# A hybrid decoder layer on eight cores: pooling order, chunk steps, gates, state casts and the output stage rebuilt

**Profile.** The page is one execution under the profiler, slowest core; times in us unless marked ns, Lnnn a source line. Parts: engine busy times, 40 slices in busy tenths (PEclk is TensorE's granted clock), DMA queues, the critical chain, the costliest instruction groups (busy, mean ns, idle before and its releaser), DMA issues.

```text
span 870.4 us, 15520 instructions; the slowest of 8 cores (858.5 to 870.4 us)
## 1 busy us (share of the span) xinstructions
PE 743.8 (85%) x4528; PEld 385.5 (44%) x4528; DVE 434.5 (50%) x1009; ACT 300.3 (35%) x637; POOL 120.1 (14%) x255
## 2 busy tenths in 40 slices
PE   1998899999899999989999889999768778778763
PEld 1644444545345555545554545555323333333321
DVE  2855355264625665546655556544533454353542
ACT  3643323333225444444444444444321221211111
POOL 2520000000001221111221121110111011011120
PEclk9999899999999999999999999999878988898998
DMA  8994030133053235327252573422557222433484
GB/s 214 266 190 86 3 59 2 26 51 67 19 101 70 73 76 130 88 41 168 73 122 86 74 102 118 107 65 64 119 95 223 73 96 74 146 88 106 122 49 169
DMA packets 51889, 84.81 MB, mean 97 GB/s; under 512 B 5190, under 2 KB 40130, under 8 KB 51794
## 3 DMA queue, kind: packets, MB, share of 16 engines
q1 hardware_dynamic: 46338, 64.41, 27.6%
q0 software_dynamic: 5472, 19.42, 14.9%
HBM read 75.83 MB, written 27.85 MB: 119 GB/s over the span
## 4 chain that ended last, share of the span: by engine, by line
PE 57%; DVE 21%; issue 10%; DMA 8%; ACT 2%; DVEq 1%; POOL 1%; SPq 0%; ACTq 0%; POOLq 0%
PE ps L656 33%; PE ps L1228 10%; DVE reg_a L1134 4%; DVE reg_a L1097 4%; DMA yT<-xp 3%; DVE yT L1199 3%; DMA xnT<-xp 3%; DVE stt L1149 2%; PE ps L941 2%; PE ps L676 2%; DVE xnT L1262 2%; PE ps L1076 2%; PE ps L960 2%; DVE xnT L1244 2%; PE ps L992 2%
## 5 line engine op out<-in xcount | busy, mean ns | idle before, releaser
L656 PE MATMUL ps<-xnT,wslot 128*128 128x512 bf16 (+2 forms) x1920 | 392.1, 353 | 9.1 <-ACT reg_a L772 4.9
L656 PEld LDWEIGHTS ps<-xnT,wslot 128*128 128x128 bf16 x1920 | 169.0, 99 | 177.7 <-issue 23.7
L1228 PE MATMUL ps<-wslot,yT 128*128 128x512 bf16 x544 | 146.6, 426 | 50.6 <-DVE yT L1199 23.6
L1149 DVE BATCH_NORM_STATS2 stt<-ps 128x6 f32<-128x256 f32 x68 | 29.3, 431 | 175.2 <-PE ps L1076 175.2
L1228 PEld LDWEIGHTS ps<-wslot,yT 128*128 128x128 bf16 x544 | 55.4, 107 | 130.2 <-issue 89.1
L1167 POOL TENSOR_TENSOR stt<-stt,mhalf 128x1 f32<-128x1 f32 x68 | 37.3, 549 | 468.8 <-DVE stt L1160 468.8
L1184 ACT ACTIVATE reg_a<-ps,stt 128x256 bf16<-128x256 f32 x68 | 38.2, 563 | 111.3 <-POOL stt L1169 111.3
L871 DVE SCALAR_TENSOR_TENSOR yT<-ps,cst,yT 128x512 bf16<-128x512 f32 (+1 forms) x40 | 26.5, 670 | 64.4 <-ACT yT L781 59.7
L1007 DVE SCALAR_TENSOR_TENSOR reg_a<-ps,EX,cst 128x128 bf16<-128x128 f32 x68 | 23.9, 351 | 66.1 <-PE ps L992 53.3
L960 PE MATMUL ps<-wslot,xnT 128*128 128x256 bf16 (+1 forms) x432 | 56.0, 273 | 0.4
L982 ACT ACTIVATE reg_a<-ps,EX 128x256 bf16<-128x256 bf16 (+1 forms) x68 | 32.0, 471 | 50.4 <-PE ps L964 50.4
(11 more groups left out here) (165 smaller groups left out, 798.7 us busy)
## 6 DMA issues: line engine op xcount, KB each, us to landing
reg_a<-sC SPq DMA_DIRECT2D x64, 256.0 KB, 3.6
C_sample<-reg_a SPq DMA_DIRECT2D x64, 256.0 KB, 2.7
wslot<-wi POOLq DMA_DIRECT2D x28, 512.0 KB, 9.9
yT<-xp SPq DMA_DIRECT2D x16, 512.0 KB, 12.4
xnT<-xp SPq DMA_DIRECT2D x16, 512.0 KB, 10.5
y_prompt<-xnT SPq DMA_DIRECT2D x16, 512.0 KB, 5.5
wslot<-wo POOLq DMA_DIRECT2D x8, 512.0 KB, 9.9
C_prompt<-reg_a SPq DMA_DIRECT2D x4, 256.0 KB, 8.9
```

The source lines that it names most:

```text
L656: ins = pe.matmul(out=ps[:, bank, 0:n], lhsT=wt[:, k, f0:f0 + 128], rhs=xnT[:, k, c0:c0 + n], start=(k == 0), stop=(k == 7))
L1149: dve.bn_stats(out=s[:, 0:6], in_=ps[:, bank, 0:256]).then_inc(*tick("dve_st", i, 0))
L1228: ins = pe.matmul(out=ps[:, bank, :], lhsT=yT[:, ic, c0:c0 + 128], rhs=wt[:, o0:o0 + 512], start=(ic == 0), stop=(ic == 15))
```

**Old kernel.**

| what | value |
|---|---|
| device time, three runs | 863.03, 864.59, 875.38 us; median 864.59 |
| span of the profiled execution (its own time), the slowest core (5) | 870.4 us |
| spans of the eight cores | 858.5 to 870.4 us |
| PE busy | 743.8 us, 85% of the span |
| DVE busy | 434.5 us, 50% |
| ACT busy | 300.3 us, 35% |
| POOL busy | 120.1 us, 14% |
| DMA | 84.81 MB, a mean of 97 GB/s |
| granted PE clock, mean of the profiled core | 0.953 |

**Reference program.**

```python
xn = rms_norm(h, norm_w)
proj = xn @ w_in                                   # 1024 -> 7176 columns
u_a, z_a, q, k, v, o, z_b, i_pre, f_pre = split(proj)
pooled, pool_rows = causal_multiscale_pool(u_a, pool_prev, pos0)   # windows 2/4/8/16, mean minus the token
mixed = einsum('btgc,gcd->btgd', pooled, w_pool)   # 4 groups of 256 channels
y_a = mixed * pool_scale * silu(z_a)
...
# mLSTM, 4 heads of 256, in chunks of L tokens (a chunk of 16 meta tokens first)
s   = einsum('bhtd,bhsd->bhts', q, k) * W          # W = exp(D - m_t), causal
num = inter * einsum('bhtd,bhde->bhte', q, C) + einsum('bhts,bhse->bhte', s, v)
qn  = inter * einsum('bhtd,bhd->bht', q, n) + sum(s)
h   = num / maximum(abs(qn), exp(-m_t))
C_new = decay * C + einsum('bhs,bhsd,bhse->bhde', w_end, k, v)
n_new = decay * n + einsum('bhs,bhsd->bhd', w_end, k)
...
y_b = layernorm(h) * mhln_w * sigmoid(o) * silu(z_b)
y = concat([y_a, y_b]) @ w_out
```

**Modification.**

- **Pooling order** (`units_pool`, `units_front`). The za units of group 0 stand ahead of the u units of group 1, and those of each further group among the mixes of the group before. silu(za) is written straight into `yT`, and `dve_c` multiplies there in place; `szt` is gone. The o and z units of rows 0 and 1 move behind the mixes of groups 1 to 3, and their b = 3 pairs into steps 2 and 3 of head 0.
- **utok**: four fp32 transposes of what ACT has evicted (`ust` and the end of `u`) in place of 16 matmuls.
- **Fills**: every step of heads 0 to 2 has two units, or at t = 9 four pairs of b = 4 units joined in one bank each (`oo`, `zz`, `qq`, `kk`: `pe_both`, `act_both`, `dve_gate_both`). v of head 3 is made in its steps 0 to 4 (`v3t`), the first three chunks in `vk`; from t = 3 its `vk` (k transposes alone) uses bank 7. The output begins at t = 5 of head 3 instead of t = 4.
- **Order within a step**: H5 ahead of NR, U and T1 on PE; on DVE the gate products last, H5 ahead of the statistics, and in the output steps the norm of the tile before between the two adds. ACT casts the sample state ahead of the second unit. H5 of the sample chunk comes a step later.
- **State cast**: bf16 of the prompt state is made on POOL (`pool_Cbf`) instead of DVE.
- **Sample states**: `zq` and the four scaled copies on ACT give way to a band and a scaled copy for each sequence on POOL (`pool_seq`); T1's matmuls use all 128 rows and columns.
- **Queues**: four state buffers instead of six, each next load behind the store of the step; nine weight slots and a new load order; x loads one a step from t = 4 of head 3; n of the prompt is gathered by POOL, transposed by PE and stored in rows once.
- **Load and end**: u and q units of b = 4 between the first x tiles, ACT's Square called once ahead of them, one k unit ahead of the gate chain; the last output tile is squared, normed and stored in halves.

The core of the diff:

```diff
-NCF = 6
+NCF = 4
...
+def units_front(fill_, mixes):
+
+    seq = []
+    for i in range(5):
+        seq += [fill_[i]] + mixes[2 * i:2 * i + 2]
+    return seq + fill_[5:]
...
+    seq = units_za(0) + units_u(1)
+    seq += [z1[0], ("utok", 1)] + units_front(z1, units_mix(0))[1:] + units_fm("k", 1)
+    seq += units_u(2) + [z2[0], ("utok", 2)] + units_front(z2, units_mix(1))[1:] + g0[0:6]
...
+    if t == 9:
+        return [("oo", h + 1), ("zz", h + 1)], [("qq", h + 1), ("kk", h + 1)]
+    if t in (2, 3):
+        a = qk_pair("qk"[t - 2], h, 3) if h > 0 else gate_pair(0, t - 2, 3)
+    elif t in (6, 7, 10, 11, 14, 15):
+        a = qk_pair("qk"[t % 2], h + 1, (t - 6) // 4)
+    else:
+        a = gates_next(h)[t]
+    return a[0:1], a[1:2]
...
-            for k in range(8):
-                pe.matmul(out=ps[:, bank, 0:256], lhsT=xnT[:, k, CS:CS + 128], rhs=wt[:, k, :], start=(k == 0), stop=(k == 7))
...
+                pe.transpose(out=ps[:, bank, 128 * ib:128 * ib + 128], in_=ust[ib], identity=identf)
...
+        def pool_seq(pool, h, j):
...
+            pool.tensor_copy(out=band[J % 2][:, :, 120:128], in_=qs[:, :, 8 * j:8 * j + 8]).then_inc(*tick("pool_band", h, j))
+            pool.tensor_scalar(out=kwm[J % 3][:, :], in0=ktok[h % 2][:, :], scalar1=Wf[h % 2][:, j:j + 1], scalar2=None,
+                               op0=ALU.mult).then_inc(*tick("pool_kwm", h, j))
...
+        def pool_Cbf(pool, h, ct):
+
+            pool.wait_ge(*is_free(("U", h, ct)))
+            if ct >= 2:
+                pool.wait_ge(*due("pe_NR", h, ct - 1))
+            elif h >= 1:
+                pool.wait_ge(*due("pe_NR", h - 1, 15 + ct))
+            pool.tensor_copy(out=C_bf[ct % 2][:, :, 0:257], in_=C_st[h % 2][:]).then_inc(*tick("pool_Cbf", h, ct))
...
-                pe.matmul(out=ps[32 * g:32 * g + 32, 6, 0:256], lhsT=zq[:, dc, 128 * v + 32 * g:128 * v + 32 * g + 32], rhs=Csb[J % 2][:, dc, :],
-                          start=False, stop=(v == 3 and dc == 1))
+                pe.matmul(out=ps[:, 6, 0:256], lhsT=band[J % 2][:, dc, 120 - 8 * j:248 - 8 * j], rhs=Csb[J % 2][:, dc, :],
+                          start=False, stop=(j == NSEQ - 1 and dc == 1))
...
-                        sp.dma_start(out=n_prompt[h1].rearrange("(dc p o) -> p dc o", p=128, o=1), in_=C[:, :, 256:257], **NCD
-                                     ).then_inc(*land(f"Cout{h1 % 2}", h1))
...
+                        if J >= 1 and J - 1 + NCF < 64:
+                            load_C(J - 1 + NCF)
```

More of the change, by code:

```diff
@@ L170, in fill_late, with gates_of, qk_use, gate_order @@
 def fill_late(s):
-    return [("out", s - 55, 0)], [("out", s - 55, 1)]
+    return [("out", s - 56, 0)], [("out", s - 56, 1)]
 def step_of(s):
     return divmod(s, 17)
-NSTEP = 70
+NSTEP = 71
 def fill_of(s):
     return fill_late(s) if s >= 68 else fill(*step_of(s))
+def gates_of(units):
+    return [(u[1], u[2]) for u in units if u[0] == "z"] + [(2 * u[1], 4) for u in units if u[0] == "zz"]
+def qk_use(x, h, b):
+    return (x + x, h) if h >= 1 and b == 4 else (x, 2 * h + 1, b)
+def gate_order():
+    order = {}
+    for row in range(2):
+        for b in BL[:4]:
+            order[(row, b)] = len(order)
+    for s in range(NSTEP):
+        before, after = fill_of(s)
+        for row, b in gates_of(before + after):
+            n = 1 + max(order.values())
+            order[(row, b)] = n
+            if b == 4:
+                order[(row + 1, b)] = n
+    return order
@@ L509, in dve_load @@
             dve_xb(dve, 0)
-            for i in range(18):
+            dve_xnT(dve, 0)
+            dve_xb(dve, 1)
+            dve_xnT(dve, 1)
+            dve_xb(dve, 2)
+            dve_xnT(dve, 2)
+            dve_xb(dve, 3)
+            for i in range(3, 18):
                 if i < 17:
@@ L665, in pe_proj, with pe_both @@
             feature_major(pe, wslot[W_SLOT[(x, row // 2)]], 128 * (row % 2), c0, n, bank).then_inc(*tick(f"pe_{x}", row, b))
+        def pe_both(pe, use):
+            x, h = use
+            c0, n = block_cols(x[0], 4)
+            w_ready(pe, x[0], h)
+            bank = pe_claim(pe, use)
+            wt = wslot[W_SLOT[(x[0], h)]]
+            for dc in range(2):
+                for k in range(8):
+                    ins = pe.matmul(out=ps[:, bank, n * dc:n * dc + n], lhsT=wt[:, k, 128 * dc:128 * dc + 128], rhs=xnT[:, k, c0:c0 + n],
+                                    start=(k == 0), stop=(k == 7))
+            ins.then_inc(*tick(f"pe_{x}", h))
         def pe_mix(pe, use):
@@ L712, in pe_unit @@
                 pe_nout(pe)
+            elif len(use) == 2:
+                pe_both(pe, use)
             else:
@@ L1034, in act_kwm @@
-        def act_kwm(act, h):
-            act.wait_ge(*due("dve_Wm4", h, 1))
-            act.wait_ge(*is_free(("vk", h, SC)))
-            if h >= 1:
-                act.wait_ge(*due("pe_T1", h - 1, NSEQ - 1))
-            for v in range(4):
-                ins = act.activation(out=kwm[:, v, :], in_=ktok[:, :], func=AF.Copy, scale=Wm4[:, v:v + 1])
-            ins.then_inc(*tick("act_kwm", h))
+            dve.tensor_reduce(out=qi[:, h % 2:h % 2 + 1], in_=qtmp[:, :], op=ALU.add, axis=AX.X).then_inc(*tick("dve_qi", h))
```

740 lines of the change are left out of this document (430 added, 310 removed), and 7 rows, old and new, of the table W_SLOT.

**After the run.**

| kernel | median us | runs |
|---|---|---|
| before | 863.98 | 863.03 to 875.38 (4) |
| changed | 716.88 | 716.39 to 717.08 (4) |

The account below looks back on a forecast made before the run. PE bounds the kernel, waiting because of the order in which engines are asked. Step 0 at 234.5, heads 0 to 2 to 539.5, output start 576.7, output to 713.3, end 7.4: 720.7, so 720 us; range 703 to 735.

Parts of the forecast that it names:

- Load and gates: Load stage: same transfers feed the same tiles and the gate chain still ends on DVE; 0 us, -1.3 to +1.0.
- Pooling: Pooling stage: idle time, slow matmuls, waits, u tokens and four moved units save 23.0 us; step 0 at 234.5.
- Steps: Heads 0 to 2: steps fall from 6.54 to 5.65 us, 51 making 288; with charges, ending at 539.5.
- The 0.31 of the edges: Recurrence: 0.31 us a step lost at edges of matmuls using 32 rows or columns; whole-array matmuls remove it.
- The 0.58 of S: Recurrence: S waits 0.58 us a step until DVE frees bank 2; H5 ahead of NR removes it.
- POOL against DVE: Gate steps: POOL's cast collides with DVE's gate product; 0.3 us in each of 27, 8 us (0 to 16).
- rival A: Recurrence: POOL and DVE together bind the step, 6.25 instead of 5.65 us; total 743 us, chance 0.15.
- State loads: Heads 0 to 2: with four buffers, eight loads land late, 0.75 us each; 6 us (0 to 15).
- Head 3 and the output's start: Head 3, steps 0 to 4, 29.2 us; then first output step waits for w_out, x and norm weights, 8 us.
- Output steps: Twelve output steps: the 1.27 and 1.71 us waits go; 8.4 us each (8.2 to 12), 100.8 in all.
- rival B: Output stage becomes bound by DMA, 12 us a step, +43; total 763 us, chance 0.12.
- Rival D: Slower: POOL sets the step, NR waiting for the cast in every one; over 882 us, chance 0.02.

Follow-up runs that it names:

- squares ahead: The changed kernel with ACT's squares of the x tiles two tiles further ahead of the load stage's projection units: 706.81 us.
- za behind: The changed kernel with the ten za units of group 0 put behind the u units of group 1 again: 723.29 us.
- T1 narrow: The changed kernel with both pairs of sample-state matmuls back on 32 columns and 32 rows, waits, band and scaled copy kept: 733.95 us.
- state loads first: The changed kernel with each state load put ahead of the step's wait and store on SP: 716.49 us against 716.98 in the same group.
- k transposes on banks 0, 1: The changed kernel with head 3's k transposes from step 3 on banks 0 and 1 in turn instead of bank 7: 739.71 us.
- H5 last: The changed kernel with H5 behind the sample-state matmuls on PE and the state update on DVE, the cast staying on POOL: 730.22 us.

**Why the prediction was right, and where it was not.**

The time is right to 0.5%, but not because every term was: on the profiled core 13 us too little in two terms stand against 18 too much in others. That they nearly cancel is luck.

- **Load and gates: the step that failed.** "The same transfers feed the same tiles ... I take 0", from -1.3 to +1.0. It is +11.5 on the profiled core and 10.2 in the time. The transfers are the same, but the step looked only at them and at the gate chain, and not at how far ACT's list runs ahead of PE's; undoing that took the loss away (squares ahead). So step 0 began at 243.92, where near 234 was named as the sign of being right. The wait in the gate chain, too, was not filled: it is 1.1 us, and had been 0.4.
- **Pooling**: 154.7 from the load's end to the first unit of step 0 forecast, 152.7 measured (243.92 - 91.21). Its largest part was undone by itself: za behind, 6.6 forecast (6.5, as 56 x 0.216 is 12.1 and not 12.0), 6.3 measured. The trace agrees with the rest, whose parts were not tried one by one.
- **Steps**: 5.65 forecast and measured; heads 0 to 2 in all 305 forecast (539.5 - 234.5) and 296.8 measured, since of the charges of 17 us on top of 288 only 8.8 came, and 6.5 on a core without a late state load, most of that in the steps at a change of head. The 0.31 of the edges is shown (T1 narrow). The 0.58 of S was given to H5's place alone; the runs show that H5's place and the cast's leaving DVE both take away from one loop, and that the prediction charged as a cost a move that is itself worth 8 us or, without the other, 27.
- **POOL**: cast, scale and copy in a step were put at 1.7 us of POOL; they take 0.63 + 0.93 + 0.31 = 1.9. The scale is far from the memset's rate, and the cast near it, below the 0.77 us that was estimated for it:

```profile
L1193 POOL TENSOR_SCALAR reg_g<-reg_a,Wf 128x256 bf16<-128x256 bf16 x64 | 59.3, 927 | 0.0
L1260 POOL CAST reg_a<-reg_a 128x514 bf16<-128x514 f32 x64 | 40.2, 628 | 7.2 <-DVE reg_a L1247 6.9 <-issue 0.3
...
L1192 POOL COPY reg_b<-reg_g 128x16 bf16<-128x16 bf16 x64 | 19.6, 307 | 3.7 <-ACT reg_a L1125 2.7 <-POOL reg_g L1181 0.9
```

- **POOL against DVE**: 8 us were charged, 0 came. The collision is real, and goes both ways: the gate product takes 0.91 us here and took 0.68, POOL's copy takes 0.65 beside it and 0.20 without it, and POOL's cast takes 1.08 where a product, itself of 0.69 us, started 0.08 ahead of it, and else 0.61:

```profile
354.20 1.08 POOL L1260 CAST reg_a<-reg_a 128x514 bf16<-128x514 f32 x1
...
482.95 0.20 POOL L1192 COPY reg_b<-reg_g 128x16 bf16<-128x16 bf16 x1
...
524.51 0.61 POOL L1260 CAST reg_a<-reg_a 128x514 bf16<-128x514 f32 x1
...
524.76 0.91 DVE L971 SCALAR_TENSOR_TENSOR yT<-reg_t 128x512 bf16<-128x512 f32 x1
...
525.07 0.65 POOL L1192 COPY reg_b<-reg_g 128x16 bf16<-128x16 bf16 x1
```

The product starts behind the cast and is the later of the two: the cast ends 0.36 us into it, and so it does in all 21 products of 0.90 us or more. The copy is later than the product and ends 0.05 us behind it. The rule of the Trainium skill (SBUF — State Buffer, Summary: rules for kernel authors), that of two such instructions the later one stands until the other has ended, agrees with these rows. The collision costs nothing since DVE's round leaves it that room while PE sets the step (the step from 522.08 to 527.73 has this product in it and is 5.65): rival A fails by that, not by the absence of the collision.
- **State loads**: 6 forecast; on the mean core 1.4, on single ones up to 3 (state loads first). ACT waiting for state loads was one of the signs of being wrong, and it came: 11.2 us in heads 0 to 2 on the profiled core, which took 2.2 us more there than a core without late loads.
- **Head 3 and the output's start**: 29.2 and 8 forecast; 30.6 measured up to the first output matmul, and 1.9 (571.35 to 672.07 is 100.7 for 12 steps of 8.23). PE waits for no w_out load, only once for the first x, 1.1 us.
- **Output steps**: 8.4 forecast, 8.23 measured, at full clock, which is PE's columns; rival B falls, with 214 GB/s moved and no wait. That the halves alternate over bank 7 is worth 1.43 a step, not 1.27 (k transposes on banks 0, 1). This stage has the largest gain, and the larger part of it was not undone by any run: of the 5.3 us between a step of 13.53 before and 8.23 now, the bank brings back 1.43 and the narrow matmuls 0.31 (a step of 8.54). The rest, some 43 us in 12 steps, is by the trace mostly the 1.71 us wait for H5 and the matmuls at a lower granted clock (16 in 5.30 us, now in 3.62). It is not H5's place within the step, as with H5 last the output stays as it is (135.5); that it is the chunk's being two steps ahead is not shown.
- **The end**: the late x load belonged to the element store, shown from both sides; 7.4 forecast, 7.3 measured. What the prediction missed is that in the changed kernel this store would have cost some 26 us more besides (31 in all): its removal and the shorter lead of the state loads hang together.
- Rival D falls: NR never waits for POOL.
